# The first norm of a decoder layer, tile by tile: order of loads, squares, roots and turns

## The diff under test

The identity (128 of the 1289 columns of the constants) is loaded alone ahead of x; the gain comes right behind the first tile of x, then the remaining tiles, the first weight unit, the other 1161 columns, the vectors and the rest. ScalarE runs one root on the preset `ss` before x is there, so that the root's table is the first it loads. Mean, root, reciprocal and scaling are made for each tile by itself; VectorE takes tile n-1 from PSUM behind the scaling of tile n. TensorE begins with x and turns the vectors and the shift state between the first product group and the second.

```diff
-    consts_loaded = sem("consts_loaded"); vectors_loaded = sem("vectors_loaded"); x_loaded = [sem(f"x_loaded{n}") for n in range(NTILE)]
+    consts_loaded = sem("consts_loaded"); identity_loaded = sem("identity_loaded"); table_warm = sem("table_warm"); vectors_loaded = sem("vectors_loaded"); x_loaded = [sem(f"x_loaded{n}") for n in range(NTILE)]
     gain_loaded = sem("gain_loaded"); shift_state_loaded = sem("shift_state_loaded"); pool_state_loaded = sem("pool_state_loaded"); low_rank_loaded = sem("low_rank_loaded"); pool_mix_loaded = sem("pool_mix_loaded")
     weights_loaded = [sem(f"weights_loaded{n}") for n in range(NU)]
     zeros_written = sem("zeros_written")
@@ -292,20 +292,15 @@
 
     @block.sync
     def _(sp):
-        sp.dma_start(cst[:, :], a["consts"]).then_inc(consts_loaded, 16)
+        sp.dma_start(cst[:, 0:P], a["consts"][:, 0:P]).then_inc(identity_loaded, 16)
         for n in range(NTILE):
             src = a["x_prompt"][0, n * P:(n + 1) * P, :] if n < 4 else a["x_sample"].rearrange("b t d -> (b t) d")
             sp.dma_start(xt[0:ROWS[n], n, :], src).then_inc(x_loaded[n], 16)
-        sp.dma_start(gmix[:, :], a["norm_mix"][0].rearrange("(p k) -> p k", k=KD)).then_inc(gain_loaded, 16)
-        for at, name, n in ((0, "shift_mu", ZB), (14, "decay_w0", 4), (18, "iclr_a0", 4), (22, "k_k", 4), (26, "k_a", 4),
-                            (34, "ln_x_w", 4), (38, "ln_x_b", 4), (42, "pool_scale", 4)):
-            sp.dma_start(rows[at:at + n, :], a[name][0].rearrange("(r c) -> r c", c=P)).then_inc(vectors_loaded, 16)
-        sp.dma_start(rows[30:34, :], a["r_k"][0].rearrange("(j q) d -> j (q d)", q=2)).then_inc(vectors_loaded, 16)
-        sp.dma_start(sh_in, a["state_shift"][0]).then_inc(shift_state_loaded, 16)
-        for n, (kind, i) in enumerate(units):
-            if n >= NU:
-
-                sp.wait_ge(product_ready, last_use[n - NU] + 1)
+            if n == 0:
+                sp.dma_start(gmix[:, :], a["norm_mix"][0].rearrange("(p k) -> p k", k=KD)).then_inc(gain_loaded, 16)
+
+        def load_unit(n):
+            kind, i = units[n]
             if kind == "in":
                 dst = ring[:, n % NU, :].rearrange("p (k m) -> p k m", k=KD)
                 src = a["w_in"][0][:, i * P:(i + 1) * P].rearrange("(p k) m -> p k m", k=KD)
@@ -314,6 +309,20 @@
                 w = a["w_branch_a" if kind == "ba" else "w_branch_b"][0]
                 src = w[:, i * P:(i + 2) * P].rearrange("(k p) m -> p k m", p=P)
             sp.dma_start(dst, src).then_inc(weights_loaded[n % NU], 16)
+
+        load_unit(0)
+        sp.dma_start(cst[:, P:], a["consts"][:, P:]).then_inc(consts_loaded, 16)
+        for at, name, n in ((0, "shift_mu", ZB), (14, "decay_w0", 4), (18, "iclr_a0", 4), (22, "k_k", 4), (26, "k_a", 4),
+                            (34, "ln_x_w", 4), (38, "ln_x_b", 4), (42, "pool_scale", 4)):
+            sp.dma_start(rows[at:at + n, :], a[name][0].rearrange("(r c) -> r c", c=P)).then_inc(vectors_loaded, 16)
+        sp.dma_start(rows[30:34, :], a["r_k"][0].rearrange("(j q) d -> j (q d)", q=2)).then_inc(vectors_loaded, 16)
+        sp.dma_start(sh_in, a["state_shift"][0]).then_inc(shift_state_loaded, 16)
+        for n, (kind, i) in enumerate(units):
+            if n >= NU:
+
+                sp.wait_ge(product_ready, last_use[n - NU] + 1)
+            if n:
+                load_unit(n)
             if n == 1:
                 sp.dma_start(w2z[0:64, :], a["decay_w2"][0]).then_inc(low_rank_loaded, 16)
                 sp.dma_start(a2z[64:128, :], a["iclr_a2"][0]).then_inc(low_rank_loaded, 16)
@@ -472,12 +481,20 @@
     @block.scalar
     def _(act):
         act.wait_ge(dve_wrote, 1)
+        nc.scalar.activation(ss[:, :], ss[:, :], ACT.Sqrt).then_inc(table_warm, 1)
+        act.wait_ge(table_warm, 1)
+
+        def root(n):
+            act.wait_ge(mean_square_ready, n + 1)
+            nc.scalar.activation(ss[0:ROWS[n], n:n + 1], ss[0:ROWS[n], n:n + 1], ACT.Sqrt).then_inc(root_ready, 1)
+
         for n in range(NTILE):
             act.wait_ge(x_loaded[n], 16)
             nc.scalar.activation(ARBK[0:ROWS[n], n * D:(n + 1) * D], xt[0:ROWS[n], n, :], ACT.Square,
                                  accum_out=ss[0:ROWS[n], n:n + 1]).then_inc(squares_summed, 1)
-        act.wait_ge(mean_square_ready, 1)
-        nc.scalar.activation(ss[:, :], ss[:, :], ACT.Sqrt).then_inc(root_ready, 1)
+            if n:
+                root(n - 1)
+        root(NTILE - 1)
         act.wait_ge(zeros_written, 4)
         act.wait_ge(vectors_taken, 1)
 
@@ -626,24 +643,34 @@
             dve.wait_ge(dve_wrote, done[0])
 
         link(v.memset(ss[:, :], 1.0))
-        dve.wait_ge(squares_summed, NTILE)
-        v.tensor_scalar(ss[:, :], ss[:, :], 1.0 / D, RMS_EPS, ALU.mult, ALU.add).then_inc(mean_square_ready, 1)
-        dve.wait_ge(root_ready, 1)
-        link(v.reciprocal(ss[:, :], ss[:, :]))
-        for n in range(NTILE):
-            v.tensor_scalar(xt[0:ROWS[n], n, :], xt[0:ROWS[n], n, :], ss[0:ROWS[n], n:n + 1], None, ALU.mult).then_inc(x_normed, 1)
+        dve.wait_ge(gain_loaded, 16)
+
+        def scale_tile(n):
+            r = ROWS[n]
+            dve.wait_ge(squares_summed, n + 1)
+            v.tensor_scalar(ss[0:r, n:n + 1], ss[0:r, n:n + 1], 1.0 / D, RMS_EPS, ALU.mult, ALU.add).then_inc(mean_square_ready, 1)
+            dve.wait_ge(root_ready, n + 1)
+            link(v.reciprocal(ss[0:r, n:n + 1], ss[0:r, n:n + 1]))
+            v.tensor_scalar(xt[0:r, n, :], xt[0:r, n, :], ss[0:r, n:n + 1], None, ALU.mult).then_inc(x_normed, 1)
+
+        def take_turned(n):
+            r = ROWS[n]
+            for q in range(2):
+                g = 2 * n + q
+                dve.wait_ge(x_turned, g + 1)
+                v.tensor_tensor(hT[:, 4 * q:4 * q + 4, n * P:n * P + r],
+                                bank[5 + g % 2].rearrange("p (k t) -> p k t", k=4)[:, :, 0:r],
+                                gmix[:, 4 * q:4 * q + 4].unsqueeze(2).to_broadcast([P, 4, r]), ALU.mult).then_inc(x_turned_taken, 1)
+
+        scale_tile(0)
+        for n in range(1, NTILE):
+            scale_tile(n)
+            take_turned(n - 1)
+        take_turned(NTILE - 1)
         dve.wait_ge(vectors_turned, 1)
         v.tensor_copy(vec[:, :], bank[4][:, 0:46]).then_inc(vectors_taken, 1)
         dve.wait_ge(vectors_taken, 1)
         link(v.tensor_scalar(omka[:, :], vec[:, KAW:KAW + J], -1.0, 1.0, ALU.mult, ALU.add))
-        dve.wait_ge(gain_loaded, 16)
-        for g in range(2 * NTILE):
-            n, q = g // 2, g % 2
-            dve.wait_ge(x_turned, g + 1)
-            r = ROWS[n]
-            v.tensor_tensor(hT[:, 4 * q:4 * q + 4, n * P:n * P + r],
-                            bank[5 + g % 2].rearrange("p (k t) -> p k t", k=4)[:, :, 0:r],
-                            gmix[:, 4 * q:4 * q + 4].unsqueeze(2).to_broadcast([P, 4, r]), ALU.mult).then_inc(x_turned_taken, 1)
         dve.wait_ge(shift_state_turned, 1)
         v.tensor_copy(stT[:, :, :].rearrange("p z b -> p (z b)"), bank[7][:, 0:ZB * NB]).then_inc(shift_state_taken, 1)
         dve.wait_ge(shift_state_taken, 1)
@@ -852,9 +879,7 @@
 
     @block.tensor
     def _(pe):
-        pe.wait_ge(consts_loaded, 16)
-        pe.wait_ge(vectors_loaded, 16 * 9)
-        pe.transpose(bank[4][:, 0:46], rows[:, :], ident[0:46, 0:46]).then_inc(vectors_turned, 1)
+        pe.wait_ge(identity_loaded, 16)
         for g in range(2 * NTILE):
             n, q = g // 2, g % 2
             r = ROWS[n]
@@ -864,10 +889,6 @@
             for k in range(4):
                 last = pe.transpose(bank[5 + g % 2][:, k * P:k * P + r], xt[0:r, n, 4 * q + k:D:KD], ident[0:r, 0:r])
             last.then_inc(x_turned, 1)
-        pe.wait_ge(shift_state_loaded, 16)
-        for z in range(ZB):
-            last = pe.transpose(bank[7][:, z * NB:(z + 1) * NB], sh_in[:, z * P:(z + 1) * P], ident[0:NB, 0:NB])
-        last.then_inc(shift_state_turned, 1)
         pe.wait_ge(x_turned_taken, 2 * NTILE)
 
         def group(n):
@@ -917,6 +938,14 @@
             last.then_inc(product_ready, 1)
 
         for n in range(N0):
+            if n == 1:
+                pe.wait_ge(vectors_loaded, 16 * 9)
+                pe.transpose(bank[4][:, 0:46], rows[:, :], ident[0:46, 0:46]).then_inc(vectors_turned, 1)
+                pe.wait_ge(consts_loaded, 16)
+                pe.wait_ge(shift_state_loaded, 16)
+                for z in range(ZB):
+                    last = pe.transpose(bank[7][:, z * NB:(z + 1) * NB], sh_in[:, z * P:(z + 1) * P], ident[0:NB, 0:NB])
+                last.then_inc(shift_state_turned, 1)
             if plan[n][:2] == ("lw", 0):
                 pe.wait_ge(pool_state_loaded, 16)
                 pe.wait_ge(vectors_taken, 1)
```

More of the change, by code:

```diff
@@ L298, in _ @@
             sp.dma_start(xt[0:ROWS[n], n, :], src).then_inc(x_loaded[n], 16)
-        sp.dma_start(gmix[:, :], a["norm_mix"][0].rearrange("(p k) -> p k", k=KD)).then_inc(gain_loaded, 16)
+            if n == 0:
```

(13 more changed lines are left out.)

## The program it belongs to

```python
def rmsnorm(x, g):
    xf = x.astype(jnp.float32)
    y = xf * lax.rsqrt(jnp.mean(xf * xf, axis=-1, keepdims=True) + RMS_EPS)
    return (y * g.astype(jnp.float32)).astype(x.dtype)

h = rmsnorm(x, lp['norm_mix'])          # x: 544 rows x 1024
proj = h @ lp['w_in']                   # 1024 x 4352
...                                     # pooling and RWKV-7 mixers, merge, experts, embeddings
```

## Baseline

| what | value |
|---|---|
| median of three runs | 1007.4 us (1003.8 to 1007.82) |
| the profiled execution | 1004.92 us, its span 1003.1 us |
| busy, TensorE / VectorE / ScalarE | 87% / 35% / 17% of the span |
| TensorE busy, 0 to 10 us and 10 to 20 us | 0.00 and 2.35 us |
| moved by DMA in the first 40 us | 7.27 MB |

### Its profile

How to read it: one execution, slowest core, us unless ns; L and a number is a source line. 1 busy time by engine, 2 the same in 40 slices (tenths; PEclk the granted TensorE clock), 3 DMA queues, 4 the chain that set the end, 5 groups by cost and what they waited for, 6 DMA issues and landing times. The chain is left out here.

```text
span 1003.1 us, 10637 instructions
## 1 busy us (share of the span) xinstructions
PE 867.9 (87%) x4335; PEld 556.6 (55%) x4335; DVE 351.4 (35%) x595; ACT 169.9 (17%) x292; POOL 130.8 (13%) x196
## 2 busy tenths in 40 slices
PE   2998999899999998999999978698878787861996
PEld 2886888688888877467764433333323233321442
DVE  3226765797004423518231145311101010104443
ACT  3214320000022220032001013011010101011233
POOL 0001374401101030300000000201010101010000
PEclk9999999999979999799999979699989899895998
DMA  9121222213410020031810059389999999975001
GB/s 268 46 65 42 64 81 66 61 51 116 116 43 1 2 43 23 26 84 43 298 55 10 0 188 422 126 336 422 420 420 419 421 419 420 400 292 204 10 22 68
DMA packets 69594, 165.85 MB, mean 165 GB/s; under 512 B 7722, under 2 KB 47862, under 8 KB 57125
## 3 DMA queue, kind: packets, MB, share of 16 engines
q1 hardware_dynamic: 63581, 151.44, 40.1%
q0 software_dynamic: 5968, 13.77, 4.5%
HBM read 155.34 MB, written 17.90 MB: 173 GB/s over the span
## 5 line engine op out<-in xcount | busy, mean ns | idle before, releaser
L916 PE MATMUL PB<-hT,ring 128*128 128x272 f32 x1088 | 258.4, 400 | 0.0
L916 PEld LDWEIGHTS PB<-hT,ring 128*128 128x128 f32 x1088 | 210.4, 194 | 44.8 <-DVE pooled L816 0.3
L1790 PE MATMUL PB<-wexp,BIG 128*64 128x512 f32 x512 | 132.0, 675 | 38.0 <-DMA wexp<-in_expert_up 25.3
L1790 PEld LDWEIGHTS PB<-wexp,BIG 128*64 128x64 f32 x512 | 45.4, 155 | 113.7 <-issue 113.4
L1631 DVE TENSOR_TENSOR BIG<-BIG,PB 128x256 f32<-128x256 f32 x16 | 6.8, 422 | 211.3 <-ACT BIG L1452 211.3
L916 PE MATMUL PB<-pooled,ring 128*128 128x272 f32 x256 | 60.2, 393 | 0.9 <-DVE pooled L825 0.9
L1812 PE MATMUL PQ<-wexp,BIG 128*64 128x512 f32 x256 | 58.4, 598 | 1.2 <-ACT BIG L1456 1.2
L1145 PE MATMUL PQ<-ARBK,merged 128*128 128x512 f32 x128 | 55.2, 593 | 1.6 <-DVE merged L832 1.6
L1861 PE MATMUL PQ<-wexp,mhT 128*128 128x512 f32 x128 | 56.5, 601 | 0.0
L916 PEld LDWEIGHTS PB<-pooled,ring 128*128 128x128 f32 x256 | 48.6, 190 | 11.2 <-DVE pooled L825 1.3
L1145 PEld LDWEIGHTS PQ<-ARBK,merged 128*128 128x128 f32 x128 | 24.3, 190 | 32.2 <-issue 30.1
(11 more groups left out here) (368 smaller groups left out, 1035.8 us busy)
## 6 DMA issues: line engine op xcount, KB each, us to landing
wexp<-in_expert_gate SPq DMA_DIRECT2D x16, 2048.0 KB, 15.5
wexp<-in_expert_up SPq DMA_DIRECT2D x16, 2048.0 KB, 24.3
wexp<-in_expert_down SPq DMA_DIRECT2D x16, 2048.0 KB, 25.4
ring<-in_w_in SPq DMA_DIRECT2D x34, 512.0 KB, 4.1
BIG<-in_x_prompt SPq DMA_DIRECT2D x8, 512.0 KB, 11.5
ARBK<-in_w_out SPq DMA_DIRECT2D x1, 4096.0 KB, 13.6
hd<-BIG SPq DMA_DIRECT2D x8, 512.0 KB, 5.4
wexp<-in_w_ple_gate SPq DMA_DIRECT2D x1, 4096.0 KB, 13.2
```

Source lines behind the costliest of these rows:

```text
L916: last = pe.matmul(PB[n % 2][:, h, 0:HT], w, x[:, h * HT:(h + 1) * HT], start=(k == 0), stop=(k == len(ops) - 1))
L1790: last = pe.matmul(bank[2][64 * e:64 * e + 64, :].rearrange("p (q f) -> p q f", q=2), xgT[x][:, k, 64 * e:64 * e + 64], gu, start=(k == 0) ...
```

## On the chip

The kernel now needs 0.63% less time.

The changed kernel takes 1000.46 us (median of 20 runs, 997.69 to 1008.92) against 1007.72 us for the kernel before (20 runs): a ratio of 0.9937, 95% interval 0.9919 to 0.9954. By the ratio that is 0.63% or some 6.3 us less, with 4.6 to 8.2 us inside the interval; the two medians lie 7.3 us apart. The profiled execution took 1007.70 us, 7 above the median of its kernel, so its opening is read here and its total is not.

A forecast was written before the change was run, and what follows sets the result against it. The opening before TensorE's first product group was taken to set the end: first group 7.2 us sooner, moved turns given back, about 5.9 us off 1007.4, so 1001.5 us, range 997.5 to 1005.0.

The forecast's parts named there:

- That the opening reaches the end: Before the first product group: nothing there runs beside other work that sets the end, so savings arrive nearly whole.
- The step that was mis-sized: the first tile: Opening: first tile there at about 4.7 us, its square done at about 6, scaled at about 7.5.
- The pace: Opening, VectorE per further tile: scaling 0.7, two takings 1.29 together, small operations and hops 1 us; 3.0 us in all.
- The loads: Opening: only 64 KB go ahead of x instead of 644.5 KB of constants; weight-unit transfers should not become the wait.
- The table: Opening, before the change: a table load of 1.28 us follows the first tile's arrival at 6.31 us.
- What is given back: Behind the first product group: turning the shift state, 1.01 us, and the vectors, about 0.3, is given back.
- The other side: First product groups: two or three more at a low clock like 0.82 would return some 6 us, leaving 1007.

## Afterwards

### Why the prediction was right

The forecast was 1001.5 us, faster, by 5.9 us; measured are 1000.46 us and some 6.3 us less. Direction and size hold, and so does most of the mechanism. That the two sums lie so close is in part luck: the opening, which was all that the forecast counted, gave 3.8 to 5.1 us in two traces, and about a microsecond of the measured gain goes with a higher mean granted clock, which the forecast did not have (told at the end of this section).

**The cause.** The gain comes from making the norm a row of tiles: VectorE scales tile n and takes tile n-1 while TensorE turns, instead of first scaling all five tiles and only then taking any. With that row alone undone, and the early table, the new loads and the moved turns kept, the kernel took 1006.44 us, 0.9978 of before, instead of 999.89, 0.9937 of before, and the first product group started at 25.61 us instead of 21.35 to 21.73. In the kernel before it started at 27.64. So the row brought 3.9 to 4.3 us of the 5.9 to 6.3 by which that start moved, and 4.1 us of time by the ratios (the medians lie 6.6 apart, more than the opening explains). The other 2.0 are read from the traces: 1.2 because the scalings start at 14.15 instead of 15.36, most of it the table load that no longer stands between mean and root; and 0.4 each because VectorE's copying of the turned vectors and TensorE's turning of the shift state no longer stand in the way. The early table was not undone by itself.

**That the opening reaches the end.** The forecast said that nothing runs beside the opening, so that its gain arrives at the end. TensorE works from the first group on almost without a stop, and the first distinct work behind six product groups, the turning of the pool state, has moved from 73.43 us to 69.64 and 68.32 in two traces, 3.8 and 5.1 us sooner. In the second of these executions, which took 998.73 us, the work near 940 us was still 6.2 us ahead of the kernel before. One more microsecond had come near 180 us, where the execution before was granted 0.87 and this one 1.00:

Before (stretch, TensorE busy, granted clock, DMA share, GB/s):

```profile
177.00:190.00 13.00, 9.64 (x65) 0.87 0.14 42
```

Changed, second trace:

```profile
171.50:183.40 11.90, 8.24 (x66) 1.00 0.14 45
```

The other trace of the changed kernel has 0.87 there too, so this microsecond is not the change's. With the old order of loads put back, the traced execution was 4.5 us ahead at the pool state and 4.2 at the end. But the first trace of the changed kernel ended 2.8 us behind the kernel before, since it was granted less in later stretches. So the gain is carried to the end, and what those stretches add or take comes on top.

**The step that was mis-sized: the first tile.** The forecast had the first tile scaled at about 7.5 us and each later one 3.0 us behind. Measured: scaled at 9.98 and 10.36 us in the two traces, the next scaling 1.3 and 1.6 us behind, then 2.5 us a tile. The first tile came 2.5 to 2.9 us late and the quicker row made up 1.4 of it, so the start came at 21.4 to 21.7 instead of 20.3. (From 27.64 to 20.3 are 7.3 us, not the 7.2 that the sum carried.) The pace was over-estimated, since the small operations and hops cost 0.5 us instead of 1 and no taking stands ahead of the second scaling. Of the late first tile, 0.7 to 0.8 us are its arrival, 5.42 and 5.50 instead of 4.7. The rest has its cause on ScalarE: the first root was issued behind the square of the second tile, and that square waited for its load until 8.14 us (7.76 in the second trace). With the root put ahead of the next square, the first scaling began at 6.61 instead of 9.23 to 9.61, 0.7 to 0.8 of it because its tile came sooner in that execution, and the first group at 20.14.

**The loads.** The forecast counted on 580 KB of constants gone from ahead of x. They do bring the first tile 0.9 us sooner (5.42 against 6.31), but by the fourth tile nothing is left of it: it was squared at 11.39 before and at 11.41 after. With the old order of loads put back, nothing was left of it by the second (squared at 7.93, against 8.14 and 7.76), and the kernel took 1001.38 us, the same 0.994 of before. As forecast, no wait of TensorE for a weight unit appeared in the first 110 us.

**The table.** As forecast, 1.28 us leave the path of the first tile, and the second load, between mean and root, which the sum had not named, goes too. What leaves the first tile's path is hardly gained behind it, since the fourth tile waits for its load either way: all five squares were done at 13.57 before and at 13.34 with the row alone undone. The Trainium skill, "ScalarE: Activation LUTs", section "What ACT_TABLE_LOAD costs", gives 1283 ns for the load and about as much again for a drain. The trace agrees on the load (1.28 us) and shows no drain: before, the load at 6.31 ends at 7.59 and the square starts at 7.60; the second stands from 13.60 to 14.88, 0.03 us behind ScalarE's last work, and the root starts at 14.89.

**What is given back.** Forecast 1.3 us for the moved turns; 1.14 and 1.15 us passed between the end of the first group and the second. The second group then took 7.38 us in both traces against 7.25.

**The other side.** The forecast named a low clock: two or three groups more at the pace of the first. It did not come. Before, TensorE fell to half its clock (0.50, 1.2 GHz instead of 2.4) at 27.7 us, just behind the start of the first group, and rose again at 31.1. In the changed kernel it fell at about 19.9 or 17.6, while TensorE was still turning tiles with pauses, and rose at 26.8 or 24.5. The first group took about 9.15 us before and 10.00 and 9.05 after, where a group at full clock takes 7.25 to 7.4; every later group of the opening ran at 1.00. Two single microseconds of the second trace (stretch, busy, clock, DMA share, GB/s) show the two paces, four matmuls against six:

```profile
23.00:24.00 1.00, 1.00 (x4) 0.50 1.09 256
...
25.00:26.00 1.00, 1.00 (x6) 1.00 0.69 201
```

So the low clock cost the first group some 1.8 us before, and 2.7 and 1.7 after: the changed kernel lost 0.9 us more by it in one trace and nothing in the other.

**What stays open.** The opening is 3.8 or 5.1 us shorter, and the ratio puts the kernels 6.3 us apart. Its interval, 4.6 to 8.2 us, holds the second and not the first. Executions of one kernel spread over 8 to 11 us, and the granted clock of later stretches differs between executions of the same kernel (0.70 and 0.93 near 390 us). Each timed execution also has its mean granted clock, and over the executions of both kernels the time falls by some 0.7 us for each 0.001 of it. A straight line through these points puts the changed kernel 5.3 us lower at the same clock (32 executions against 31, 95% interval 4.6 to 6.1), which fits the opening; and it stood at 0.9318 in the mean against 0.9303, which by that line is another 1.0 us. By the same reading the kernel with the row alone undone lies 4.3 us above the changed one (3.2 to 5.3). This is a fit to executions on record, not an experiment, and whether the change itself brings the higher mean clock was not settled.

### What to carry to other kernels

Where a stage ahead of the steady work runs as square all, scale all, turn all, take all, make it a row over tiles, and price it by the engine that has most to do for one tile (here VectorE, 2.5 us), plus the first tile's way through. In such a row, look on each in-order engine for a small operation of tile n that was placed behind a large one of tile n+1 that still waits for data. Bytes moved away from ahead of the first tile brought nothing here, because the first tile waited for the second, which came no sooner.

### What the runs showed of the hardware

TensorE ran its first turns at half pace, although the clock's view shows 1.00 there. Three microseconds full of the same turns in the second trace of the changed kernel (stretch, busy, matmuls, clock, DMA share, GB/s) tell it:

```profile
11.00:12.00 1.00, 1.00 (x6) 1.00 1.17 338
...
15.00:16.00 1.00, 1.00 (x8) 1.00 1.16 207
...
18.00:19.00 1.00, 1.00 (x5) 0.50 1.15 247
```

The single turns start 0.21 us apart in the first and in the last, and 0.11 apart in the second within a group of four. So the pace at 11 us is the one that 18 us shows at half clock (0.50, 1.2 GHz). The trace holds no record of the clock ahead of 14.23 us, and where there is none the view shows 1.00. In two other traces, too, the pace doubles where the record begins: at 16.52 us in the first trace of the changed kernel, at 24.26 in the kernel before.

With the root ahead of the next square this reaches into the product groups. The first group is shown at 1.00 throughout:

```profile
20.14:29.47 9.33, 9.33 (x33) 1.00 0.69 182
```

Yet it took 9.33 us, and its first microseconds hold three matmuls each instead of six. All four full tiles had been turned at the slow pace (1.94 to 1.95 us each), the record begins at 23.80 us, and there the pace doubles. Where record and pace disagree, the pace is the better witness.

After that rise the recorded clock fell to 0.50 in the midst of work and rose again: at 27.7 us for 3.4 us in the kernel before, at 19.9 and 17.6 us for 6.8 us in two executions of the changed kernel. Half clock while TensorE waits for VectorE anyway is nearly free: from the second scaling to the first group 10.50 us passed with every turn at the slow pace (the root ahead of the next square), and 10.53 in the first trace of the changed kernel, which had the fast pace from 16.5 to 19.9 us. Inside a product group such a stretch cost half its length or a little more (1.8 us for 3.4, 2.7 for 5.0, 1.7 for 3.1).
